# Layer 1's second expert table read in whole blocks and multiplied by dense coefficient matrices, in place of gathered rows

**Trace summary.** One profiled execution on the slowest core, in us unless ns is written; L12 is line 12 of the kernel. 1 busy time (PEld: TensorE's weight loads), 2 busy tenths in 40 slices (PEclk: granted clock), 3 DMA queues, 4 the chain that ended last, 5 costly groups with the idle time before them and its releaser, 6 DMA issues.

```text
span 1692.9 us, 15069 instructions
## 1 busy us (share of the span) xinstructions
PE 1329.8 (79%) x4882; PEld 773.2 (46%) x4882; DVE 1035.3 (61%) x2464; ACT 367.4 (22%) x843; POOL 985.1 (58%) x1038
## 2 busy tenths in 40 slices
PE   9989788597767897858877797889887888565666
PEld 8976544254334564323443455545354443222222
DVE  3446476476665656746777734466767763776664
ACT  1111222111212222322312122232222211211111
POOL 0045466566665565646566564365667657566664
PEclk9989899798877898978988798889988978777887
DMA  9579999999998999999999999799999989899997
GB/s 333 178 298 349 352 342 356 380 355 387 394 364 326 334 394 406 403 405 404 403 406 375 360 348 403 272 359 363 355 406 392 353 323 374 328 361 379 373 379 285
DMA packets 197711, 607.65 MB, mean 359 GB/s; under 512 B 17596, under 2 KB 50436, under 8 KB 197636
## 3 DMA queue, kind: packets, MB, share of 16 engines
q0 software_dynamic: 147456, 536.94, 82.9%
q1 hardware_dynamic: 50048, 69.73, 11.8%
q10 hardware_dynamic: 132, 0.04, 0.0%
HBM read 605.59 MB, written 1.05 MB: 358 GB/s over the span
## 4 chain that ended last, share of the span: by engine, by line
PE 40%; issue 15%; POOL 13%; DMA 12%; DVE 11%; another core or an unknown queue 6%; ACT 2%; SPq 1%; POOLq 0%; DVEq 0%; ACTq 0%
PE sums L897 23%; POOL rows L654 13%; PE banks L754 8%; DVE rows L1717 6%; DMA rows<-in_peer_u,expert 5%; PE banks L771 5%; DMA rows<-in_peer_v,expert 4%; DMA wring<-in_attn_w_q 1%; DVE h L1708 1%; PE banks L812 1%; PE sums L763 1%; DMA h<-in_x 1%; ACT soft_diag L1274 1%; SPq L613 0%
## 5 line engine op out<-in xcount | busy, mean ns | idle before, releaser
L897 PE MATMUL sums<-rows,soft_diag 128*128 128x512 f32 x1764 | 856.8, 646 | 225.4 <-issue 118.5
L654 POOL DMA_INDIRECT rows<-in_peer_v,expert x512 | 495.8, 968 | 458.9 <-PE sums L897 248.5
L1717 DVE SCALAR_TENSOR_TENSOR rows<-rows,xn_near 128x1024 f32<-128x1024 f32 x512 | 604.0, 1217 | 235.0 <-DMA rows<-in_peer_u,expert 164.0
L897 PEld LDWEIGHTS sums<-rows,soft_diag 128*128 128x128 f32 x1764 | 362.0, 209 | 693.7 <-issue 592.5
L654 POOL DMA_INDIRECT rows<-in_peer_u,expert x512 | 487.1, 951 | 235.6 <-issue 148.2
L1274 ACT ACTIVATE soft_diag<-ident,coef 128x128 f32<-128x128 f32 x446 | 139.2, 389 | 52.3 <-issue 21.3
L1266 ACT ACTIVATE gelu<-dots 128x8 f32<-128x8 f32 (+1 forms) x65 | 13.5, 207 | 573.8 <-DVE rows L1717 375.5
L754 PE MATMUL banks<-xT,wring 128*128 128x128 f32 x512 | 68.1, 287 | 29.8 <-issue 26.0
L1779 DVE SCALAR_TENSOR_TENSOR soft_diag<-banks,soft_diag 128x512 f32<-128x512 f32 (+1 forms) x8 | 7.7, 958 | 125.2 <-ACT soft_diag L1299 119.0
L1708 DVE SCALAR_TENSOR_TENSOR h<-rows,coef,h 128x1024 f32<-128x1024 f32 x63 | 80.7, 1280 | 0.0
L754 PEld LDWEIGHTS banks<-xT,wring 128*128 128x128 f32 x512 | 64.5, 202 | 34.9 <-issue 34.8
(11 more groups left out here) (220 smaller groups left out, 1008.2 us busy)
## 6 DMA issues: line engine op xcount, KB each, us to landing
wring<-in_w_kv SPq DMA_DIRECT2D x14, 1024.0 KB
rows<-in_peer_u,expert POOLq DMA_INDIRECT x512
rows<-in_peer_v,expert POOLq DMA_INDIRECT x512
wkept<-in_peer_w_query SPq DMA_DIRECT2D x8, 1024.0 KB
rows<-in_conv_w_in SPq DMA_DIRECT2D x7, 1024.0 KB, 11.9
wring<-in_peer_w_query SPq DMA_DIRECT2D x7, 1024.0 KB
wring<-in_attn_w_q SPq DMA_DIRECT2D x7, 1024.0 KB
wkept<-in_conv_w_out SPq DMA_DIRECT2D x4, 1024.0 KB
```

Source lines behind the costliest of these rows:

```text
L654: nc.gpsimd.indirect_dma_start(row[j], None, table, bass.IndirectOffsetOnAxis(ap=expert[n % 2][:, k:k + 1], axis=0)).then_inc(landed[j], 16)
L897: last = nc.tensor.matmul(sums[:, half, :], diag[:, k % GROUP, :], v_row[k % V_SLOTS][:, half * 512:(half + 1) * 512], start=(first and k ...
L1717: nc.vector.scalar_tensor_tensor(out=u_row[j], in0=u_row[j], scalar=1.0, in1=xn_near[:, :, :].rearrange("p a d -> p (a d)"), op0=ALU.mult, ...
```

**Starting point.**

- median of 3 runs: 1686.02 us (1676.65 to 1687.81)
- span of the profiled execution: 1692.9 us
- PE, DVE, POOL, ACT busy: 1329.8, 1035.3, 985.1, 367.4 us
- moved by DMA: 607.65 MB, mean 359 GB/s
- of it gathered rows of u and v: 536.94 MB
- granted TensorE clock, stretches of the table below: 0.80 to 0.96

**Reference program.**

```python
def one_chunk(xc):                      # 128 tokens; the sequence has two chunks
    q = (xc @ w_query).reshape(C, PEER_HEADS, 2, PEER_KEY_DIM)          # 8 heads
    s = jnp.einsum('chpd,hpnd->chpn', q, subkeys).astype(jnp.float32)   # 128 keys a side
    s1, i1 = lax.top_k(s[:, :, 0], PEER_TOPK)                           # 16 of each side
    s2, i2 = lax.top_k(s[:, :, 1], PEER_TOPK)
    cand = (s1[..., :, None] + s2[..., None, :]).reshape(C, PEER_HEADS, PEER_TOPK * PEER_TOPK)
    top_s, top_c = lax.top_k(cand, PEER_TOPK)
    idx = (jnp.take_along_axis(i1, top_c // PEER_TOPK, axis=-1) * PEER_N_KEYS
           + jnp.take_along_axis(i2, top_c % PEER_TOPK, axis=-1))
    gate = jax.nn.softmax(top_s, axis=-1)
    act = jax.nn.gelu(jnp.einsum('chkd,cd->chk', u_tbl[idx], xc).astype(jnp.float32), approximate=False)
    coef = (gate * act).astype(xc.dtype)
    return jnp.einsum('chk,chkd->cd', coef, v_tbl[idx])                 # tables: 16384 x 1024 a layer
```

**Change tried.** In layer 1 no v rows are gathered. The picks, scores and dots of a chunk's 8 heads are kept side by side (128 of them for each token). When a chunk's picks and coefficients are there, each token's two one-hot lists (128 picks by 128 keys of either side, one scaled by the coefficients) are multiplied on TensorE into a 128 x 128 matrix, four tokens to a bank, and copied into dense[c], so that dense[c][:, b, :] is the matrix of coefficients, rows of block b by tokens. For chunk 0 the one-hots are made by TensorE matmuls and ScalarE (Abs, then Relu), for chunk 1 mostly by VectorE. The v table is then read as 64 pairs of blocks of 128 rows, 1 MB a pair, into a ring of four, and every block is multiplied by dense. dense[1] lies where the u slots were. The first 20 pairs are read for chunk 0 alone and again later for chunk 1 alone; the other 44 serve both. Ten of the 20 come after the building of dense[0], ten between the buildings of dense[1].

```diff
     NB = D // COLS
-    TAIL_PE = (8, 9, 10, 12)
-    TAIL_DVE = (11, 13, 14)
+    DENSE = LAYERS // 2 * NH
+    QUAD = 4
+    QUADS = P // QUAD
+    HOT = 3
+    V_PAIRS = KEYS // 2
+    V_RING = 4
+    BUILT_BY_ACT = 2
+    ALONE = (10, 10)
...
+        ROW = 4 * D
+        picks = [nc.alloc_sbuf_tensor_at(f"picks{c}", [P, 8, HEADS * TOPK], F32, offset=rows_at + (U_SLOTS + c) * ROW)
+                 for c in range(CH)]
+        dense = [nc.alloc_sbuf_tensor_at(f"dense{c}", [P, KEYS, P], F32, offset=at)
+                 for c, at in enumerate((rows_at + (U_SLOTS + CH) * ROW, xT_at))]
+        v_blocks = nc.alloc_sbuf_tensor_at("v_blocks", [P, V_RING, 2, D], F32, offset=wkept_at)
...
+
+        def picked_at(n):
+            return picks[chunk_of(n)][:, 0:2, in_chunk(n)] if n > DENSE else picked[:]
+
+        def dot_at(n, k):
...
+
+        first, second = ALONE
+        both = list(range(first + second, V_PAIRS))
+        v_loads = [(i, (0,)) for i in range(first + second)]
+        later_pairs, put = [], 0
+        for i, pair in enumerate(both):
+            later_pairs.append((pair, (0, 1)))
+            while (put + 1) * (len(both) + 1) <= (i + 1) * (first + second) and put < first + second - 2:
+                later_pairs.append((put, (1,)))
+                put += 1
+        v_loads += later_pairs + [(pair, (1,)) for pair in range(put, first + second)]
+        assert all(sorted(p for p, cs in v_loads if c in cs) == list(range(V_PAIRS)) for c in range(CH))
...
+            v_of_layer = peer_v[LAYERS - 1].rearrange("(b p) d -> p b d", p=P)
+            for m, (pair, _) in enumerate(v_loads):
+                if m == 0:
+                    wait_filled(sp, "queries", 1, HEADS // 2 - 1)
+                if m >= V_RING:
+                    sp.wait_ge(pair_used, m - V_RING + 1)
+                sp.dma_start(v_blocks[:, m % V_RING], v_of_layer[:, 2 * pair:2 * pair + 2, :]).then_inc(pair_landed[m % V_RING], 16)
...
                     gather(u_row, j, u_table, n, g * GROUP + j, u_landed)
+                if n >= DENSE:
...
+            def take_apart(g):
+
+                for side in range(2):
+                    bank = take("apart", side, g)
+                    at = bank.rearrange("p (t k) -> p t k", k=KEYS)
+                    nc.tensor.matmul(at, picks[0][:, side, :],
+                                     ident[:, QUAD * g:QUAD * g + QUAD].unsqueeze(2).to_broadcast([P, QUAD, KEYS]), start=True, stop=False)
+                    nc.tensor.matmul(at, ident[:, 0:1].to_broadcast([P, P]),
+                                     picks[0][:, 7, :].unsqueeze(1).to_broadcast([P, QUAD, KEYS]),
+                                     start=False, stop=True).then_inc(bank_done, 1)
+
+            def build(c, g):
+
+                if c == 0:
+                    pe.wait_ge(hot_by_act[0], g + 1)
+                    pe.wait_ge(hot_by_act[1], g + 1)
+                else:
+                    pe.wait_ge(hot_by_dve[0], g + 1)
+                    done_by_act = sum(built_by_act(i) for i in range(g + 1))
+                    if built_by_act(g):
+                        pe.wait_ge(hot_by_act[1], QUADS + done_by_act)
+                    else:
+                        pe.wait_ge(hot_by_dve[1], g + 1 - done_by_act)
+                bank = take("dense", c, g)
+                at = hot[:, (QUADS * c + g) % HOT]
+                for t in range(QUAD):
+                    last = nc.tensor.matmul(bank[:, t * KEYS:(t + 1) * KEYS], at[:, 1, t, :], at[:, 0, t, :], start=True, stop=True)
+                last.then_inc(bank_done, 1)
+
...
+            def expand(m):
+
+                pair, chunks = v_loads[m]
+                pe.wait_ge(pair_landed[m % V_RING], 16 * (m // V_RING + 1))
+                for c in chunks:
+                    begins = not any(c in cs for _, cs in v_loads[:m])
+                    ends = not any(c in cs for _, cs in v_loads[m + 1:])
+                    order = [(i, half) for half in range(2) for i in range(2)] if ends else [(i, half) for i in range(2) for half in range(2)]
+                    for i, half in order:
+                        last = nc.tensor.matmul(sums_of(c, half), dense[c][:, 2 * pair + i, :], v_blocks[:, m % V_RING, i, half * 512:(half + 1) * 512],
+                                                start=(begins and i == 0), stop=(ends and i == 1), skip_group_check=True)
+                        if ends and i == 1:
+                            last.then_inc(sums_done[c], 1)
+                if not ends:
+                    last.then_inc(pair_used, 1)
 
...
+            for m in range(2, PAIRS_OF_HEADS):
+                query_pair(1, m)
+                score_pair(1, m)
+            transpose_coefs(0)
+            pe.wait_ge(counted, 1)
+            for g in range(QUADS + 1):
+                if g < QUADS:
+                    take_apart(g)
+                if g:
+                    build(0, g - 1)
+            wait_read(pe, "dense", 0, QUADS - 1)
+            for m in range(ALONE[0]):
+                expand(m)
+            transpose_picks()
+            transpose_coefs(1)
+            m = ALONE[0]
+            for g in range(QUADS):
+                build(1, g)
+                if (g + 1) * ALONE[1] // QUADS > g * ALONE[1] // QUADS:
+                    expand(m)
+                    m += 1
+            wait_read(pe, "dense", 1, QUADS - 1)
+            pe.wait_ge(dot_done, TOPK * STEPS)
+            while m < len(v_loads):
...
+            def one_hots_apart(g):
+
+                wait_hot_free(act, 0, g)
+                at = hot[:, g % HOT]
+                for side in range(2):
+                    n = FILL["apart", side, g]
+                    assert fills[n][0] == "act" and n > read_last[0]
+                    read_last[0] = n
+                    act.wait_ge(bank_done, n + 1)
+                    nc.scalar.activation(at[:, side].rearrange("p t k -> p (t k)"), banks[:, fills[n][1], :], ACT.Abs).then_inc(bank_read["act"], 1)
+
+            def one_hots_made(g):
+
+                at = hot[:, g % HOT]
+                for side in range(2):
+                    wait_read(act, "apart", side, g)
+                    flat_at = at[:, side].rearrange("p t k -> p (t k)")
+                    made = nc.scalar.activation(flat_at, flat_at, ACT.Relu, scale=-1.0, bias=1.0)
+                    if side:
+                        made.then_inc(hot_by_act[1], 1)
                     else:
-                        weigh(n, b, 1)
-
+                        ready = mark(made)
+                act.wait_ge(act_step, ready)
+                for t in range(QUAD):
+                    scaled_one = nc.scalar.activation(at[:, 0, t, :], at[:, 0, t, :], ACT.Copy, scale=xn[:, QUAD * g + t:QUAD * g + t + 1])
+                scaled_one.then_inc(hot_by_act[0], 1)
+
+            def second_one_hots(g):
+
+                wait_hot_free(act, 1, g)
+                act.wait_ge(counted, 2)
+                at = hot[:, (QUADS + g) % HOT, 1]
+                for t in range(QUAD):
+                    ready = mark(nc.scalar.activation(at[:, t, :], picks[1][:, 7, :], ACT.Abs, scale=-1.0,
+                                                      bias=xn[:, 2 * P + QUAD * g + t:2 * P + QUAD * g + t + 1]))
+                act.wait_ge(act_step, ready)
+                flat_at = at.rearrange("p t k -> p (t k)")
+                nc.scalar.activation(flat_at, flat_at, ACT.Relu, scale=-1.0, bias=1.0).then_inc(hot_by_act[1], 1)
+
+            def dense_made(c, g):
+
+                if c == 1 and g == 0:
+                    act.wait_ge(dot_done, TOPK * STEPS)
+                read(("dense", c, g), dense[c][:, :, QUAD * g:QUAD * g + QUAD], lambda bank: bank.rearrange("p (t k) -> p k t", k=KEYS))
 
...
+                if g < QUADS:
+                    one_hots_apart(g)
+                if g:
+                    dense_made(0, g - 1)
+                if g < QUADS:
+                    one_hots_made(g)
+            raise_tops(1)
+            read(("pickT",), xn[:, P:3 * P], lambda bank: bank[:, 0:2 * P])
+            gelu_of_dots(1)
+            read(("coefT", 1), xn[:, 0:P], lambda bank: bank[:, 0:P])
+            for g in range(QUADS):
+                if g + 2 < QUADS and built_by_act(g + 2):
+                    second_one_hots(g + 2)
+                dense_made(1, g)
             nc.scalar.preload_act_table_set("natural_log_exp_and_others")
-            norm_sums("final", 0)
-            weigh(2 * first, 0, 1)
-            pair_queried(1, 2)
-            pair_scored(1, 2)
-            weigh(2 * first + 1, 1, 0)
...
+            def dense_step(n, at, scored):
+
+                chunk = chunk_of(n)
+                if n % HEADS == 0:
+                    dve.wait_ge(dot_done, TOPK * n)
+                    near(chunk)
+                if n == STEPS - 1:
+                    shift_tops(1)
+                dot_group(n, n % 2, 0, late=(n - 1, 1 - n % 2, 1, 1 - chunk) if n == DENSE else None)
+                if n == DENSE:
```

(204 more changed lines are left out.)

128 lines of the change are left out of this document (50 added, 78 removed).

**Predicted.** It took DMA to bound layer 1 before, and VectorE the steps after the change; last dot at 1430 us plus a 470 us tail behind it gave 1900 us. It predicted 1895 us, between 1845 and 1945.

**Effect.** Slower: a run takes 14.1% more time than it did.

The changed kernel takes 1918.13 us (median; 1912.42 to 1928.66) against 1686.91 us before (1676.65 to 1710.99): ratio 1.1405, 95% interval 1.1333 to 1.1478. The profiled execution has a span of 1910.3 us, against 1692.9.

The account below looks back on a forecast made before the run.

Parts of the forecast that it names:

- What bounded the kernel before: Layer 1 before the change: DMA bound, queues near 1.0 busy, dots waiting for u rows; steps from 890 us take 800 us.
- The steps: Layer 1's sixteen steps: VectorE bounds each at 27 to 29 us, 540 us with mixer work, last dot near 1430.
- Chunk 0's matrices: Built beside steps 24 to 31: some 160 us, then ten pairs, 34 us, ending at about the last dot.
- Its own prices: Chunk 0's building, each of 32 quads: four 128x512 matmuls at 0.86 us, four 128x128 at 0.13 us an instruction.
- the sum: Whole kernel: last dot at 1430 us plus 470 us behind it, end at 1900 us.
- The tail: After the last dot: chunk 1's builds and ten pairs 75 us, 432 matmuls 370 to 385, final norm 10; 470 us.
- the upper figure: 432 matmuls left after chunk 1's building: 385 us at clock 0.96, against 370 us at full clock.
- The way to end faster: The strongest faster case: DMA still sets time, 46 MB less saves 128 us, end 1558 us; faster by over 1%: 0.02.

**Why the prediction was right, and where it was off.**

The main cause: the change moves layer 1's second product behind the last dot product, where TensorE's float32 matmuls alone set the time. The last 436 matmuls of 128x512 took 374 us with TensorE busy for all of it, and from the start of the last dot to the end it is 475 us, where it was 20. The steps in front became 225 us shorter, so the kernel lost 217 us in the profile. Leaving out half of the columns of these matmuls brought that stretch to 187 us and the kernel to 1.0186 times the kernel before; leaving out 80 of 84 MB of reads left it at 1.1375 times, against 1.1405 for the change. So it is matmuls and not reads.

- **What bounded the kernel before.** The prediction said DMA, with dots waiting for u rows, and put the start of layer 1's steps at 890 us and their length at 800. The trace has 884 us, and 789 us to the start of the last dot. DMA was 0.96 and 0.94 busy in the two halves of layer 1's steps, and the dots waited 84.6 us for u rows, which fits. But no run shows that DMA alone set the pace: VectorE also waited 79.7 us there for the mixer's work on ScalarE.
- **The steps.** It said 27 to 29 us for a step bound by VectorE, 540 us for sixteen with the mixer, last dot at 1430. Measured: 564 us, last dot starting at 1435. Of this 34 us were a wait that it did not see: in the last step VectorE stood still for one exp that ScalarE had behind chunk 0's building in its program order. This wait did not move the end, since TensorE was busy with its ten pairs until 25 us after the last dot. Without those 34 us steps 24 to 31 took 230 us, 28.8 each. With that building moved behind the last dot, and the exp before it, they took 216, 27.0 each. Which part of the work taken away made the steps shorter (gathers, diagonal matmuls, the eighth v rows on VectorE) was not separated.
- **Chunk 0's matrices.** It said 160 us, then ten pairs, over at about the last dot. This is the term that was mis-sized: the building took 224 us. (Its own prices give some 144 us for the matmuls; the time by which ScalarE would slow or stall was not in the sum.) At its steady pace of 4.33 us a quad 32 quads are 139 us; the other 85 were stalls, and matmuls at the lower clock behind them. It was over at 1424 us and its ten pairs at 1461, so the building of chunk 1 began some 25 us after the last dot had ended. With 28 of the 32 quads left out the kernel took 1.096 times the kernel before, 75 us less than the change (57 us in the traces), so this stage was on the path.
- **The tail.** It said 75 us of chunk 1's building with ten pairs, 370 to 385 us for 432 matmuls, and 10 for the end: 470 from the last dot. Measured from the start of chunk 1's building: 68, 374 (some 371 without the four matmuls of the twentieth pair) and 7, 449 in all. The last dot had started 26 us before, so from there it is 475; those 26 us are the first ten pairs, which the prediction had in front of the last dot. The two instructions of 0.43 us for each matmul, taken from the diagonal matmuls of the kernel before, carried over. The granted clock was 1.00 there, not the 0.96 of the upper figure. The Trainium skill, FP8 and Floating Point Precision, TensorE Precision Notes, says that true FP32 takes four passes through the array. The trace agrees if a pass takes one column a cycle, which no run here shows by itself: 0.86 us is then four times 512 columns at 2.4 GHz (0.213 us).
- **The way to end faster.** It said that 46 MB less at 359 GB/s would give 1558 us if DMA went on setting the time. The bytes did go, 607.65 to 561.63 MB, but in the tail DMA was 0.50 busy. The saving of bytes was real and lay on a resource that no longer bound.
- **The 20 early pairs.** With none read for chunk 0 alone, all 512 matmuls took 440 us at the end, and from the start of the last dot it was 501 us instead of 475. The ratio, 1.1546 (1.1464 to 1.1628), is above the change's, but the intervals overlap.

The errors partly cancelled, and so much of the closeness is luck. Chunk 1's building began at 1461 us and not at 1430, 31 us later, though layer 1 began 18 us earlier than 890; from there to the end it took 449 us and not 470, 21 less, mostly because the sum had priced the matmuls at the upper figure. That gives 1910 us in the profile where 1900 was the sum.

**What to carry to other kernels.**

Before trading gathered rows for dense blocks, count the matmuls that can only start once the last pick is known, and price them at the instruction time of the kernel at hand: here 432 at 0.86 us against an end that was 20 us away. A saving of bytes is worth nothing in a stage where another engine has no gaps. Where one engine holds a long side job in program order, place the short results that another engine needs ahead of it. Here one exp behind the building held the last dots for 34 us; it cost nothing only because TensorE was busy with other work for longer.

**What the runs showed of the hardware.**

Beside the steps, ScalarE's and TensorE's work on chunk 0's matrices stalled for up to 11 us at a time, and between the stalls ran at 4.33 us a quad. ScalarE waited at 1268.2 us for a bank whose last matmul had ended at 1267.3, and went on at 1279.56, and VectorE's next waiting instruction started at 1279.57; GpSimd had ended its burst of gathers at 1278.1. Of the five next long waits of ScalarE (3.6 to 7.8 us), four ended 0.1 to 2.9 us after such a burst and one, at 1361.99 us, in the midst of one. With the same building behind the last dot it took 142.8 us instead of 224, without such stalls. That it is the gathers, and not the searches and dots of VectorE that run in the same stretch, was not separated, and by what path an engine is held is open. Behind the long stalls TensorE worked at half speed for a time: two 128x512 instructions took 1.9 us instead of 1.02, and the granted clock was 0.76 from 1270 to 1320 us against 1.00 in the tail, 1.2 and 2.4 GHz mixed. With 28 of the 32 quads left out the clock was 0.50, which is 1.2 GHz, over 90 us in which TensorE was busy for 0.69 us. The Trainium skill, TensorE: Matmul & The Clock Gate, What's actually happening, says that the throttled state is the default and that activity releases it; the trace agrees.
